# A decoder step with expert retrieval: background work spread by durations, search as a pipeline, logistic functions as exp and ln

## The diff under test

Three things. First, a tile's search is split into `begin_items` (loads, output products, norm) and `search_items`, where the heads are shifted against each other: at step t stand q of head t, qT of head t-1, sc of head t-2, and best, sums and pick of head t-3; where a next tile follows in the chain, its `begin_items` stand among the last heads of this one. Second, the background is dealt out by a table of durations (`COST`) instead of by the number of items, in spans: tile 1 alone (`SOON` = 1) over the first 120 slots, then tiles 2 and 3, the mixer and tile 4 over slots 128 to 504, and each later tile over 118 slots of its period. Third, in this part's mixer a logistic function is computed on ScalarE alone, as exp(-ln(1 + exp(-x))); VectorE's additions and reciprocals go. (The second part of the program keeps them.)

```diff
+COST = {"out": 3.6, "norm2": 4.5, "hT": 2.4, "q": 3.6, "qT": 0.8, "sc": 0.8, "best": 2.4, "sums": 2.2, "pick": 2.6,
...
+def search_items(n, after_head, ending):
+
+    order = [("hT", n, 0)]
+    for t in range(PH + 3):
+        if t < PH:
+            order += [("q", n, t)]
+        else:
+            third = len(ending) * (t - PH) // 3
+            order += ending[third:len(ending) * (t - PH + 1) // 3]
+        if t >= 3:
+            order += [("best", n, t - 3)]
+        if 1 <= t < PH + 1:
+            order += [("qT", n, t - 1)]
+        if t >= 3:
+            order += [("sums", n, t - 3)]
+        if 2 <= t < PH + 2:
+            order += [("sc", n, t - 2)]
+        if t >= 3:
+            order += [("pick", n, t - 3)] + after_head(t - 3)
+    order += [("softmax", n, 0)]
...
-    until = C0 * SLOTS - 8
-    at = 0
-    for s, slot in enumerate(slots):
-        period = s // SLOTS - 1
-        if s < until:
-            share = len(first) * (s + 1) // until
-            order += first[at:share]
-            at = share
...
+    def chain(tiles):
+        items = begin_items(tiles[0]) if tiles else []
+        for n in tiles:
+            items += search_items(n, lambda hd: [], begin_items(n + 1) if n + 1 in tiles else [])
+        return items
+
+    spans = [(with_rows_in(chain(range(1, SOON + 1)), 1), 0, SLOTS - 8),
+             (chain(range(SOON + 1, C0)) + mixer_items() + with_rows_in(prepare_items(C0), C0), SLOTS, C0 * SLOTS - 8)]
+    for n in range(C0 + 1, TILES):
+        items = prepare_items(n)
+        lo = (n - 1) * SLOTS
+        spans.append((with_rows_in(items, n) if n < CHUNKS else items, lo, lo + SLOTS - 10))
+    work = [[] for _ in slots]
+    for items, lo, hi in spans:
+        cost = [COST.get(what, 0.0) for what, n, k in items]
+        done_cost, total = 0.0, sum(cost)
+        for item, c in zip(items, cost):
+            work[lo + min(int((hi - lo) * done_cost / total), hi - lo - 1)].append(item)
+            done_cost += c
...
+            def logistic(to, of):
+
+                act_chain(nc.scalar.activation(to, of, ACT.Exp, scale=-1.0))
+                act_chain(nc.scalar.activation(to, to, ACT.Ln, bias=1.0))
+                return nc.scalar.activation(to, to, ACT.Exp, scale=-1.0)
...
-                    nc.scalar.activation(ey, y, ACT.Exp, scale=-1.0).then_inc(ey_done, 1)
+                    logistic(ey, y).then_inc(ey_done, 1)
...
-                        nc.scalar.activation(eA, pj[0][:], ACT.Exp, scale=-1.0).then_inc(gate_in_done, 1)
+                        logistic(eA, pj[0][:]).then_inc(gate_in_done, 1)
...
-                step_chain(nc.vector.tensor_scalar(ey, ey, 1.0, None, ALU.add))
-                step_chain(nc.vector.reciprocal(ey, ey))
...
-                gate_chain(nc.vector.tensor_scalar(gtmp, eA[:, 0:DV], 1.0, None, ALU.add))
-                gate_chain(nc.vector.scalar_tensor_tensor(out=gtmp, in0=eA[:, DV:], scalar=1.0, in1=gtmp,
-                                                          op0=ALU.add, op1=ALU.mult))
+                gate_chain(nc.vector.tensor_tensor(gtmp, eA[:, 0:DV], eA[:, DV:], ALU.mult))
                 if g_ == 2:
-                    gate_chain(nc.vector.reciprocal(gtmp, gtmp))
```

More of the change, by code:

```diff
@@ L1354, in place, with begin_items @@
     return m // C1, C0 + m % C1, m % 2
-def prepare_items(n):
-    order = [("tile_in", n, 0)]
-    if n in (0, C0):
-        order = [("search_in", n, 0)] + order
-    order += [("out", n, k) for k in range(4)] + [("norm2", n, 0), ("x2_out", n, 0), ("hT", n, 0)]
-    for hd in range(PH):
-        order += [("q", n, hd)]
-        if hd:
-            order += [("sc", n, hd - 1), ("best", n, hd - 1), ("sums", n, hd - 1)]
-        order += [("qT", n, hd)]
-        if hd:
-            order += [("pick", n, hd - 1)]
-    order += [(what, n, PH - 1) for what in ("sc", "best", "sums", "pick")] + [("softmax", n, 0)]
+COST = {"out": 3.6, "norm2": 4.5, "hT": 2.4, "q": 3.6, "qT": 0.8, "sc": 0.8, "best": 2.4, "sums": 2.2, "pick": 2.6,
+        "softmax": 1.0, "idxT": 0.5, "p": 3.6, "gate": 2.0, "pre": 2.5, "t1": 1.5, "powers": 1.2, "conv": 1.0,
+        "kq": 1.8, "tap": 1.2, "ev": 0.7, "y": 1.2, "ey": 0.7, "qk": 3.0, "s2": 3.0, "s2e": 1.2, "att": 1.5, "s3": 3.2,
+        "num": 1.3, "squares2": 1.0, "cst": 1.3, "mix": 4.5, "s4": 0.8, "mT": 0.5}
+def begin_items(n):
+    order = [("search_in", n, 0)] if n in (0, C0) else []
+    return order + [("tile_in", n, 0)] + [("out", n, k) for k in range(4)] + [("norm2", n, 0), ("x2_out", n, 0)]
+def search_items(n, after_head, ending):
[17 more added lines that the diff above has]
+    order += [("softmax", n, 0)]
     if n < CHUNKS:
@@ L1461, in rows_items @@
     return slots
+SOON = 1
 EARLY = 3 * (PH - 1)
 def merged_schedule():
-    order = []
-    for item in prepare_items(0):
-        order.append(item)
-        if item[0] == "x2_out":
-            order.append(("h2_in", 0, 0))
-        if item[0] == "pick" and item[2] < PH - 1:
-            order += [("u", 0, 3 * item[2] + t) for t in range(3)]
-    slots = rows_items()
-    first, other = [], []
-    for n in range(1, C0):
-        first += prepare_items(n)
-    first += mixer_items() + prepare_items(C0)
@@ L1501, in merged_schedule @@
+    for background, slot in zip(work, slots):
+        order += background + slot
     return order
```

27 lines of the change are left out of this document (12 added, 15 removed).

## The program it belongs to

```python
mix, states = _mixer(rmsnorm(x), states, w_in, ...)  # GLA and mLSTM branches, 4 heads, chunk by chunk
x = x + mix                                          # mix = (sigmoid(gate_a)*o_a + sigmoid(gate_b)*o_b) @ w_out
x = x + _peer(rmsnorm(x), wq, subkeys, u_tab, v_tab)

# inside the mixer
o_a = headnorm(gla(...)) * silu(ag)
q_b, k_b = split(silu(causal_conv(bq, bk)))
o_b = headnorm(mlstm(q_b, k_b, ...)) * sigmoid(bo)

# _peer: per token, 8 heads x 16 experts out of 16384
q = (xb @ wq).reshape(tokens, 8, 2, 128)
s = einsum('thcd,ckd->thck', q, subkeys)
sv, si = top_k(s, 16)                                # best 16 keys of each of the two sides
top_v, top_pos = top_k(sv[:, :, 0, :, None] + sv[:, :, 1, None, :], 16)
eidx = take(si[..., 0] * 128 + si[..., 1], top_pos); g = softmax(top_v)
a = gelu(einsum('td,thkd->thk', xb, u_tab[eidx]))
out = einsum('thk,thkd->td', g * a, v_tab[eidx])     # rows of 1024 numbers
```

## Where the time went without the edit

| what | us |
|---|---|
| median of three runs | 4904.73 |
| the profiled execution | 4913.59 |
| its span | 4911.6 |
| norm, gates, mixer of chunks 0 to 3 | 0 to 1130 |
| start of the third part, search of tile 0 | 1130 to 1281 |
| first period (u of tile 0; searches 1 to 3, start of the mixer) | 1281 to 1797 |
| second to fourth periods, up to the end of the mixer | 1797 to 2972 |
| reload of weights, search of tile 4, end of the fourth period | 2972 to 3201 |
| fifth to eighth periods | 3201 to 4664 |
| ninth period | 4664 to 4911 |

### Profiler output for the unedited kernel

One profiled execution on the slowest core, in us unless ns is written; L12 is line 12 of the kernel. 1 busy time (PEld: TensorE's weight loads), 2 busy tenths in 40 slices (PEclk: granted clock), 3 DMA queues, 4 the chain that ended last, 5 costly groups with the idle time before them and its releaser, 6 DMA issues.

```text
span 4911.6 us, 37680 instructions
## 1 busy us (share of the span) xinstructions
PE 3594.1 (73%) x11523; PEld 1496.1 (30%) x11523; DVE 2939.1 (60%) x7683; ACT 439.7 (9%) x1069; POOL 2275.6 (46%) x2122
## 2 busy tenths in 40 slices
PE   5698989885554288888887884677666677666677
PEld 3354535353333233333333331322122122111111
DVE  4455556564787746576676673857656657666600
ACT  2111212120000011011111110000000000000000
POOL 0000000001222227576575663567767767777764
PEclk7799989897777699899898996899899999988899
DMA  4214223223444569999899987799999999999998
GB/s 149 56 40 122 76 88 112 77 87 125 137 141 133 158 231 368 334 346 381 303 369 351 321 320 286 260 374 392 367 364 372 377 375 384 370 373 379 367 315 289
DMA packets 454272, 1285.69 MB, mean 262 GB/s; under 512 B 77136, under 2 KB 160648, under 8 KB 452040
## 3 DMA queue, kind: packets, MB, share of 16 engines
q0 software_dynamic: 308768, 1129.45, 62.6%
q1 hardware_dynamic: 145320, 154.07, 9.6%
HBM read 1244.15 MB, written 39.20 MB: 261 GB/s over the span
## 4 chain that ended last, share of the span: by engine, by line
PE 21%; DMA 19%; POOL 15%; DVE 13%; issue 7%; SPq 1%; ACT 0%; DVEq 0%; POOLq 0%; ACTq 0%
DMA c_vb<-in_peer_v,c_idxT 13%; POOL c_vb L1909 8%; PE c_acc L2089 7%; PE c_pj L2027 7%; POOL c_ub L1909 7%; DVE c_ub L2453 3%; DMA c_ub<-in_peer_u,c_idx 3%; PE c_pj L1951 2%; PE c_pW L1976 2%; DMA out_p_n<-c_extra 1%; DMA c_extra<-tail_d 1%; DVE c_extra L2302 1%; DVE c_extra L2298 1%; DVE c_es L2304 1%; DVE c_si L2265 1%
## 5 line engine op out<-in xcount | busy, mean ns | idle before, releaser
L2089 PE MATMUL c_acc<-c_vb,c_Z 128*32 128x512 f32 x4096 | 1433.4, 677 | 590.8 <-DMA c_vb<-in_peer_v,c_idxT 589.4
L2453 DVE CUSTOM_DVE_ANT_0 c_ub<-c_ub,c_h 128x1024 f32<-128x1024 f32 x1024 | 1242.1, 1224 | 844.8 <-DMA c_ub<-in_peer_u,c_idx 839.0
L1909 POOL DMA_INDIRECT c_ub<-in_peer_u,c_idx x1024 | 1078.8, 1054 | 917.1 <-DVE c_a L2453 584.2
L1909 POOL DMA_INDIRECT c_vb<-in_peer_v,c_idxT x1024 | 1139.5, 1113 | 612.5 <-PE c_acc L2089 381.8
L2089 PEld LDWEIGHTS c_acc<-c_vb,c_Z 128*32 128x32 f32 x4096 | 258.2, 116 | 1592.6 <-DMA c_vb<-in_peer_v,c_idxT 1096.8
L2027 PE MATMUL c_pj<-weights,c_extra 128*128 128x512 f32 (+1 forms) x1280 | 522.7, 560 | 47.2 <-DMA weights<-in_w_in 47.2
L826 PE MATMUL b_pj<-weights,b_hcB 128*128 128x512 f32 (+1 forms) x1280 | 525.0, 568 | 1.1 <-ACT b_s_v L1054 1.1
L482 POOL DMA_DIRECT2D weights<-in_w_in x40 | 36.1, 910 | 661.8 <-PE b_pj L826 647.6
L2027 PEld LDWEIGHTS c_pj<-weights,c_extra 128*128 128x128 f32 x1280 | 241.8, 194 | 325.2 <-issue 317.8
L826 PEld LDWEIGHTS b_pj<-weights,b_hcB 128*128 128x128 f32 x1280 | 247.6, 195 | 253.2 <-issue 246.1
L1976 PE MATMUL c_pW<-weights,c_extra 128*128 128x256 f32 (+1 forms) x720 | 209.2, 447 | 6.8 <-ACT c_extra L2117 6.8
(11 more groups left out here) (438 smaller groups left out, 3401.9 us busy)
## 6 DMA issues: line engine op xcount, KB each, us to landing
weights<-in_w_in POOLq DMA_DIRECT2D x32, 1024.0 KB, 8.0
weights<-in_w_in SPq DMA_DIRECT2D x32, 1024.0 KB, 34.6
c_ub<-in_peer_u,c_idx POOLq DMA_INDIRECT x1024, 6.3
c_vb<-in_peer_v,c_idxT POOLq DMA_INDIRECT x1024, 6.3
b_hcB<-hT_d SPq DMA_DIRECT2D x16, 512.0 KB, 5.4
b_s_C<-in_state_mlstm_c SPq DMA_DIRECT2D x8, 1024.0 KB, 12.4
out_s_c<-b_s_C SPq DMA_DIRECT2D x8, 1024.0 KB
c_extra<-hT_d SPq DMA_DIRECT2D x16, 512.0 KB, 7.2
```

Source lines behind the costliest of these rows:

```text
L1909: nc.gpsimd.indirect_dma_start(out=out, out_offset=None, in_=io[table], in_offset=bass.IndirectOffsetOnAxis(ap=at, axis=0)).then_inc(loade ...
L2089: last = nc.tensor.matmul(acc[half][j * SUB:(j + 1) * SUB, :], Z[:, lo:lo + SUB], vb[:, turn % RV, half * 512:(half + 1) * 512], start=Fal ...
L2453: nc.vector.tensor_tensor_reduce(ub[:, turn % RU, :], ub[:, turn % RU, :], h2[:, b, :], 1.0, 0.0, ALU.mult, ALU.add, a[:, b, k:k + 1]).the ...
```

## A guess before measuring

DMA bounds it from 3201 us; the second to fourth periods are near DMA and PE bounds, the first has slack. +4, -279 and +228 give -47: 4913.6 becomes 4867, less 8.9 for the runs' median, 4858; range 4780 to 4951.

## On the chip

New time over old: 0.9914, so faster.

Six runs of the changed kernel have a median of 4863.0 us (4848.7 to 4873.3), six of the kernel before beside them 4900.2 (4893.1 to 4915.5): a ratio of 0.9914, 95% interval 0.9898 to 0.9931. A second series gave 0.9902 (0.9873 to 0.9932). The profiled execution took 4865.5 us (span 4863.6). The forecast was 4858, the range 4780 to 4951; faster by more than half a per cent had 0.55. The kernel before had medians of 4900 to 4914 us in the series that follow, so changes are compared by their ratios to it, and microseconds of two series only roughly.

What follows compares the result with a forecast made beforehand.

Steps and rivals of the forecast that it cites:

- search 0: Tile 0's search at the start: three q and a second qT ahead of the first head's scores, +4 us.
- first period: Tile 1's work alone between 107 gathers for tile 0: 237 us instead of 516, a change of -279.
- searches 2 and 3: Searches of tiles 2 and 3, moved into the second period beside 57 pairs of v and u gathers: 264 us.
- gap ahead of the first projection: Mixer's start, PE waiting while SyncE issues tap loads: 45 us as before, now with the gathers stopping too.
- first projections: Mixer's first projections, with ten pairs among them and weights sharing the queues: 48 us, against 33.5 before.
- steps to the mixer's last: Sixteen mixer steps over four heads in the second to fourth periods, with 281 pairs: 1046 us.
- reload and search 4: Weights' reload and tile 4's search before the fifth period: same waits, four pairs fewer, 229 us as before.
- from the fifth period on: Periods from 3201 us on: bound by DMA, so change 0, within 10 us either way.
- The pace of the search: VectorE paces searches at 12.2 us a head: 8.7 of search and three u products of 1.15.
- The rival with a floor at 67.5: Mixer steps wait on their own chain, not on pairs; plain steps stay at 67.5 us: 4951 us, chance 0.20.
- its decisive point of 63.5: Length of a head's second step at which the whole gain is eaten; above 65 us the kernel is slower.
- Logistic functions: Mixer steps' logistic functions on ScalarE, +3.8 us each, 48 times, beside other work: 0, between -20 and +55 us.

Runs made afterwards that it cites:

- second profile: Profile of the changed kernel run once more, nothing altered; that series measured 4864.8 us, ratio 0.9902 to the kernel before.
- weights first: Changed kernel with the mixer's first tile and first weights issued ahead of the tap loads and gains on SyncE's queue; 4848.0 us, ratio 0.9872.
- Spread by count: Changed kernel with every background item counted the same in the spread instead of by its duration; ratio 0.9877 to the kernel before.

## Afterwards

### Why the prediction was right, step by step

| term | predicted | measured (second profile) |
|---|---|---|
| search 0 | +4 | +5.6 (+4.9) |
| first period | 237 | 247 (246) |
| searches 2 and 3 | 264 | 266 (264) |
| gap ahead of the first projection | 45 | 32 (33) |
| first projections | 48 | 44 (44) |
| steps to the mixer's last | 1046 | 1028 (1044), the last taken as 28 |
| reload and search 4 | 229 | 221 (226), from there |
| from the fifth period on | 0, within 10 | +19 (+11) |

The last step's 28 us are its 32 of before, less the 4.4 us by which its mT came sooner (35.1 us behind its pre for 39.5).

- **The pace of the search.** In search 2 the first keys of the first seven heads follow each other by 12.1 us (1592.7, 1604.9, 1616.9, 1629.0 and so on), in search 3 by 11.4 on average; predicted 12.2. VectorE is 0.80 busy there and the bound. The two parts of the 264 us were off against each other: search 2, taken as 137, needed 154, since tile 3's output products and norm stand in it (19.6 us ahead of its last head), and search 3, taken as 127, needed 112. That the sum came out at 266 is in part luck.
- **First period.** The stretch with the heads took 169 us for 168 predicted. The 37 gathers ahead of them took 78 for 70. Their landing there was 5.7 us where 4.9 was taken; in the prediction's own formula that makes 1.8 us a gather and 71 us with the norm, and the other 7 are not traced to a cause. These are the DMA issues of the two stretches (count, median us to landing), ahead of the heads and among them:

```profile
c_ub<-in_peer_u,c_idx POOLq DMA_INDIRECT x36, 5.7
...
c_ub<-in_peer_u,c_idx POOLq DMA_INDIRECT x72, 5.2
```

 The fit of the Trainium skill, DMA: Bandwidth & Descriptors, "Anatomy of one DMA — SWDGE (gpsimd) path", from which the prediction estimated 3.2 us, is further off.
- **The gap.** It was mis-sized, 45 for 32. It was taken from the earlier trace rows, where the two rounds of tap loads took 10.2 and 13.2 us of SyncE's queue beside u gathers; with the gathers stopping they took 8.4 and 5.5. The prediction said that the u gathers would stop there, and did not ask what that does to the loads.
- **Steps.** The second steps of the four heads took 66.6, 57.5, 62.3 and 62.1 us, mean 62.1 with 18.2 pairs a step; predicted 60.5 with 18.1. The rival with a floor at 67.5 is out, though its decisive point of 63.5 was near:

```profile
1944.80:2011.40 66.60, 60.24 (x196) 24.77 (x197) 39.53 (x100) 19.91 (x33) 41.43 (x39) 0.94 0.88 316
...
2229.10:2286.60 57.50, 55.70 (x198) 23.92 (x197) 38.30 (x99) 19.80 (x34) 41.13 (x37) 1.00 0.95 347
```

 In the shortest PE is idle for 1.8 us, and the step is PE's own work, not a wait.
- **Logistic functions.** Predicted 0 between -20 and +55; measured -11 in the old list. The cover that the prediction named (the first gate beside PE's s2, the second beside VectorE's mix) holds, and leaks 25 of 183 us when the work is doubled. The sign that it named, PE waiting no longer for qk than before, came: 0.7 us for 12.6. What was not seen is that this wait could shrink, so that VectorE's relief is worth something.
- **From the fifth period on.** The step that failed: the prediction put this at 0 because the transfers bound it, and followed the new list only up to tile 4. The same rule for the slots also places the output products of tiles 5 to 7, ahead of v; with their loads issued earlier, 1691 us instead of 1730 and 1722.
- **The reason.** The sum held, and not every sentence about it. The slack of the first period is real and the two searches do cost 264 us in the second; that their move is what gains is not shown: without it the kernel is as fast. What gained is the functions, the place of the mixer's start, and what the order and spacing of the list do together, which the runs don't take apart.

The sum also had luck. First to fourth periods came out 31 us better than its terms in one profile and 13 in the other; the periods behind gave 19 and 11 of that back. Ahead of the changed code the first profile lay 10 us later than before (1167.3 for 1157.6), the second 3 us earlier; there the two kernels are the same.

### What to carry to other kernels

When a rule assigns places to background work, look at every stretch it fills, the ones that were fine above all: the first item of each stretch is where an in-order engine can meet a load that has only just been issued. Start such a load ahead of the boundary; here that was worth about as much as the whole change. Moving work from a stage with slack into one near its bounds gains only if it costs less there than the work it displaces, so price both per pair before calling the slack a gain.

### What the runs showed of the hardware that was not expected

- Table loads cost their 1.28 us and no more in the changed kernel: 0.02 us or less idle ahead of and behind each of the 96, and 96 further loads with 96 activations, 183 us of ScalarE, lengthened the run by some 25 us.
- Two rounds of eight loads of small tap tiles took 8.4 and 5.5 us of SyncE's queue with the gathers stopping, 10.2 and 13.2 beside u gathers, and 20.0 and 18.8 with the weights first: the same instructions, in all close to three times as long. In the six kernels in which the gathers stop there the two rounds took 13 to 16 us together, in the eight in which they go on 23 to 53. Spread by count, with the tap loads ahead of the weights, the second round still took 23.4, so the weights' place on the queue is not needed for it.
- In a stretch bound by transfers 360 us at a share of 1.00 stand against 377 at 0.96 with a gap of 15.3 us in the issues; that gap was paid for. It is no rule: spread by count, with a gap of 9.3 us in the issues, the same stretch took 360 us at 0.99.
